# Order of load requests in layer 0's in-projection: modulation blocks 11 and 16 asked for ahead of the weight items they stood behind

### Which function is being tuned?

```python
mp = jnp.split(jax.nn.silu(c_ctx) @ mod_w[l] + mod_b[l], 6, axis=-1)
ms = jnp.split((jax.nn.silu(c) @ mod_w[l] + mod_b[l])[:, None, :], 6, axis=-1)
...
def token_mixers(h, p, rope=None, ctx=None):
    proj = jnp.einsum('btd,dn->btn', h, p['w_in'])
    ...   # attention, short convolution, RWKV-7, Fourier mixing
```

### What was edited?

Two requests change places with a `win` item in SyncE's program. Block 11 is asked for before item 2, not after it, and block 16 before item 4. Each request keeps its wait, so item 2 now stands behind block 11's wait (the matmuls of block 10), and item 4 behind block 16's (the matmuls of block 15). No bytes, no buffers and no instructions of another engine change.

```diff
                 load_mod(SUB_FIRST)
                 load(("win", l, 1))
-                load_mod(SUB_FIRST + 1, SUB_FIRST + 2)
+                load_mod(*range(SUB_FIRST + 1, SUB_FIRST + 4))
                 load(("win", l, 2))
-                load_mod(*range(SUB_FIRST + 3, SUB_FIRST + EARLY_TILES))
+                load_mod(*range(SUB_FIRST + 4, EARLY_AFTER_QKV))
                 load(("win", l, 3))
-                load_mod(EARLY_AFTER_QKV)
+                load_mod(EARLY_AFTER_QKV, EARLY_AFTER_QKV + 1)
                 load(("win", l, 4))
-                load_mod(*range(EARLY_AFTER_QKV + 1, SUB_LATE))
+                load_mod(*range(EARLY_AFTER_QKV + 2, SUB_LATE))
```

### What did one profiled run look like?

One profiled execution on the slowest core, in us unless ns is written; L12 is line 12 of the kernel. 1 busy time (PEld: TensorE's weight loads), 2 busy tenths in 40 slices (PEclk: granted clock), 3 DMA queues, 4 the chain that ended last, 5 costly groups with the idle time before them and its releaser, 6 DMA issues.

```text
span 2154.0 us, 49919 instructions
## 1 busy us (share of the span) xinstructions
PE 2004.7 (93%) x21362; PEld 1833.3 (85%) x21362; DVE 1148.5 (53%) x2290; ACT 768.2 (36%) x1332; POOL 355.1 (16%) x413
## 2 busy tenths in 40 slices
PE   4999998889999999999899898889889999999995
PEld 3888688876899999999899688886689899899995
DVE  3202755453767666764502565443566666666664
ACT  4331443431521122121622344331344454444542
POOL 2233315510000000000233225430000101010110
PEclk8999989999999999999999989999899999999998
DMA  9343020000244433442122020000266576566675
GB/s 341 118 141 117 6 79 7 5 3 25 93 157 157 157 106 130 157 157 99 46 79 81 3 78 10 4 4 1 100 230 211 196 229 223 182 215 222 201 226 184
DMA packets 180438, 257.32 MB, mean 119 GB/s; under 512 B 9168, under 2 KB 119200, under 8 KB 180032
## 3 DMA queue, kind: packets, MB, share of 16 engines
q1 hardware_dynamic: 175216, 237.84, 31.8%
q0 software_dynamic: 4992, 16.13, 3.1%
HBM read 239.79 MB, written 16.78 MB: 119 GB/s over the span
## 4 chain that ended last, share of the span: by engine, by line
PE 82%; DVE 9%; issue 3%; DMA 2%; ACT 2%; SPq 1%; POOL 0%; DVEq 0%; POOLq 0%; ACTq 0%
PE bank L1105 58%; PE bank L1433 9%; PE bank L1676 6%; PE bank L1422 1%; PE bank L1374 1%; PE bank L1010 1%; PE bank L1052 1%; DMA arena<-in_mod_w 1%; DVE arena L2821 1%; DVE arena L2765 1%; PE bank L1399 1%; DMA ring<-in_w_in 1%; DVE arena L2717 1%; PE bank L1362 1%; SPq L902 1%
## 5 line engine op out<-in xcount | busy, mean ns | idle before, releaser
L1105 PE MATMUL bank<-g_hi,w_hi 128*128 128x224 f32 (+1 forms) x1376 | 393.6, 286 | 10.1 <-issue 6.2
L1105 PE MATMUL bank<-g_lo,w_hi 128*128 128x224 f32 (+1 forms) x1376 | 391.6, 285 | 0.0
L1105 PE MATMUL bank<-g_hi,w_lo 128*128 128x224 f32 (+1 forms) x1376 | 390.9, 284 | 0.0
L2557 DVE TENSOR_TENSOR w_lo<-ring,w_hi 128x1024 fp32r<-128x1024 f32 x192 | 232.3, 1224 | 132.7 <-ACT w_hi L2233 122.9
L1105 PE MATMUL bank<-proj 128*128 128x320 f32 (+1 forms) x1184 | 283.5, 327 | 18.5 <-DVE proj L2294 18.5
L1433 PE MATMUL bank<-arena 64*64 64x64 f32 (+1 forms) x8640 | 262.7, 227 | 32.5 <-issue 17.9
L1433 PEld LDWEIGHTS bank<-arena 64*64 64x64 f32 x8640 | 247.2, 134 | 47.3 <-issue 23.7
L1105 PEld LDWEIGHTS bank<-g_hi,w_hi 128*128 128x128 f32 x1376 | 264.5, 192 | 12.7 <-issue 7.4
L1105 PEld LDWEIGHTS bank<-g_lo,w_hi 128*128 128x128 f32 x1376 | 264.5, 192 | 0.2
L1105 PEld LDWEIGHTS bank<-g_hi,w_lo 128*128 128x128 f32 x1376 | 264.5, 192 | 0.0
L2233 ACT ACTIVATE w_hi<-ring 128x1024 fp32r<-128x1024 f32 x192 | 201.7, 1057 | 128.1 <-PE bank L1105 113.8
(11 more groups left out here) (311 smaller groups left out, 2989.4 us busy)
## 6 DMA issues: line engine op xcount, KB each, us to landing
ring<-in_moe_w SPq DMA_DIRECT2D x100, 1024.0 KB, 7.1
ring<-in_ffn_w SPq DMA_DIRECT2D x30, 1024.0 KB, 9.3
ring<-in_mod_w SPq DMA_DIRECT2D x28, 1024.0 KB, 6.3
arena<-in_mod_w SPq DMA_DIRECT2D x20, 1024.0 KB, 9.8
ring<-in_w_in SPq DMA_DIRECT2D x20, 1024.0 KB, 7.4
ring<-in_w_out SPq DMA_DIRECT2D x8, 1024.0 KB, 8.4
ring<-in_dft SPq DMA_DIRECT2D x4, 1024.0 KB, 6.5
ring<-in_ffn_w SPq DMA_DIRECT2D x4, 768.0 KB, 6.6
```

Source lines behind the costliest of these rows:

```text
L1105: ins = mm(out, lhs[x], rhs[y], start=(first and i == 0), stop=(last and i == 2))
L2557: v.tensor_tensor(dst[1], src, f32(dst[0]), ALU.subtract).then_inc(s_lo2, 1)
```

### How long did it take before?

| what | before |
|---|---|
| time, median of 3 runs (lowest to highest) | 2155.08 us (2153.41 to 2157.78) |
| the profiled execution, its own time / its span | 2155.78 us / 2154.0 us |
| TensorE matmuls busy (share of the span) | 2004.7 us (93%) |
| chain that ended last: PE / DVE / issue / DMA | 82% / 9% / 3% / 2% |
| block 11: request, time to landing | 86.77 us, 10.43 us |
| block 16: request, time to landing | 155.09 us, 10.55 us |
| granted TensorE clock, 86.7 to 94.0 / 97.2 to 98.9 / 98.9 to 107.0 us | 1.00 / 0.62 / 0.87 |
| granted TensorE clock, 165.7 to 167.5 / 167.5 to 175.5 / 177.0 to 184.0 us | 0.55 / 0.89 / 1.00 |
| next use of the `win` item asked for just ahead of block 11 / 16 | unit 8 (tile loop of q, k, v, from 125.6 us) / unit 16 (fifth tile of the second eight) |

### What did the forecast say?

TensorE was taken as the bound, stopped by late blocks 11 and 16. Idle 6.0, short matmuls 1.4 and tiles 1.8 us sum to 9.3 us, nearly all reaching the end: 2146.0 us, range 2143.5 to 2150.5.

### Did it help?

The kernel needs nearly the same time, 0.33% less.

| | before | after |
|---|---|---|
| time, median of 10 runs each (lowest to highest) | 2154.36 us (2151.47 to 2163.21) | 2149.22 us (2139.59 to 2153.57) |
| ratio, after to before | | 0.9967, 95% interval 0.9951 to 0.9983 |
| the profiled execution, its own time / its span | 2155.78 / 2154.0 us | 2149.37 / 2147.6 us |

The ratio is 7.1 us of 2154.36, with 3.7 to 10.6 us as its interval. The kernel is faster.

A forecast was written before the change was run, and what follows sets the result against it.

The forecast's parts named there:

- The main cause: Before blocks 11 and 16: put ahead of 2 MB, both land some 2 us early, ending TensorE's 2.95 and 3.07 us idle.
- The sum: TensorE around blocks 11 and 16: idle 6.0, short matmuls 1.4 and tiles 1.8 us saved, together 9.3 us.
- slow short matmuls: Sixteen short matmuls behind each stop: 1.63 and 1.79 us where 1.00 is usual, 1.4 us to be saved.
- slow tiles: Tiles behind those short matmuls: 8.23 and 8.09 us where 7.24 is usual, 1.8 us to be saved.
- The idle part: TensorE's waits before blocks 11 and 16: 2.95 + 3.07 = 6.0 us to be saved.
- The clock term: Lower granted clock behind both stops: short matmuls 1.4 us and tiles 1.8 us to be saved.
- The queue served in order: SyncE's requests: served in order, as item 2's first half landed in 5.2 us with 2 MB more behind it.
- The weight items: Items 2 and 4 behind the moved blocks: land 2 to 4 us later, costing ScalarE idle time only.
- Blocks 12 and 17: Blocks queued behind the rest of an item: still land an estimated 2 us before use.
- The forecast's strongest case against itself: Later items put blocks 12 and 17 or units 8 and 16's splitting on path: two 5 us stops, about 2157 us; slower: 0.03.
- nearly all of the gain: Stretch behind TensorE's last projection tile: nearly all of 9.3 us reaches the end, less a small part for VectorE and ScalarE waits.

### Why was the prediction right?

**The outcome.** The forecast was 2146.0 us, within 2143.5 to 2150.5, and most likely faster by over 0.2%. The first set of runs gave 2149.22 us and a ratio of 0.9967, a second set of the same kernel 2144.93 us and 0.9961. The two sets lie 3.2 us above and 1.1 us below the forecast, so how near the single number comes is in part luck.

**The main cause, as forecast.** Two 1 MB modulation blocks stood behind 2 MB of projection weights in SyncE's queue and landed 10.4 and 10.6 us after their requests, while TensorE wanted them after 7.5 us. Asked for first, they landed in 5.2 and 5.4 us, TensorE stopped no more, and the projection stage became 9.40 us shorter (154.36 to 144.96 us). The new order with both blocks made to land after some 10.4 us again, by a second load, took 2154.98 us, as before the change (ratio 1.0008, 0.9991 to 1.0024), with a projection stage of 154.23 us: the landing time of the blocks alone carries the gain.

**The sum held: 9.3 us forecast, 9.40 measured in the stage.** Its terms were 6.0 us of idle time, 1.4 us of slow short matmuls and 1.8 us of slow tiles, all read from the same trace of before against which the 9.40 us are measured. Each block is a cost of its own: with block 11 alone moved the stage was 4.82 us shorter, with block 16 alone 4.91 us. The idle part was 2.85 to 3.33 us a stop wherever the blocks landed after some 10.5 us. The part from the clock, what the short matmuls and the tile behind them took above the usual 8.24 us, was 1.4 to 1.7 us behind seven of eight such stops and 2.88 us behind the eighth, block 16's in a second trace of the kernel before. That execution's stage took 155.60 us, 10.6 us more than the changed kernel's. So the forecast's 3.2 us of clock for both stops is what most stops show, but not a fixed price.

**The clock term, by its rows.** In the 1.7 us behind the first stop of the kernel before, the granted clock was 0.62; behind stops of over 8 us (both blocks loaded twice in the old order) it was 0.50, the lower level of 1.2 GHz, for the whole of the short matmuls. In the changed kernel it was 1.00, 2.4 GHz, over the same instructions. The longer stops cost 2.4 and 2.8 us of clock each. The Trainium skill, "TensorE: Matmul & The Clock Gate", section "Part 1: The HAM clock gate (the "warmup" mystery)", says that a gate lets TensorE run at 1.2 or 2.4 GHz by how busy it has been; the rows behind these stops agree. In layer 0's mixers they do not: behind a stop of 1.74 us one trace had TensorE busy for 13.00 of 13 us at 0.50, and another, behind the same stop, for 11.79 of 13 us at 1.00. There the measurement decides.

**The queue served in order.** The forecast read this from an item whose first half landed in 5.2 us while 2 MB more were asked for behind it. With the block in front, it landed in 5.2 us, and the item's halves in 8.8 and 10.7 us. The Trainium skill, "DMA: Bandwidth & Descriptors", section "Queues, rings and completion order", has each DMA engine take a ring's descriptors in their order, though it warns that completion need not follow it; the order of the landings here agrees with the first part.

**A size that was off.** The weight items were to land 2 to 4 us later. Item 2's second half landed 99.3 us into the execution against 93.2 before, and, as the matmuls ahead of both ended 0.8 us later in that execution, that is 5.3 us later; item 4's came 3.9 us later. It cost nothing on the path: ScalarE was idle 7.6 us for item 2, and TensorE used it first at 121.87 us without a wait. In a kernel where both items came later still (the blocks loaded twice in the new order), ScalarE was idle 11.3 us for item 2, and the projection stage was no longer than before. Blocks 12 and 17, behind part of an item, landed 1.5 and 1.7 us before their use, where 2 us were forecast. The forecast's strongest case against itself, new stops before these two blocks and a time of about 2157 us, did not come, but this margin is the thinnest.

**What reached the end.** The forecast let nearly all of the gain through. The first pair of traces seemed to say otherwise: the projection stage was 9.4 us shorter, but the stretch from its end to the dense channel mixer 3.4 us longer, and the whole execution only 6.4 us shorter. A second trace of the kernel before, nothing edited, took 339.8 us over that stretch where the first took 335.3, while the changed kernel took 338.7 and 337.5. So a loss of 3.4 us lies within the scatter, and no new wait behind the projection is shown. In the other direction, a stage made 12.2 us longer, with both blocks loaded twice in the old order, raised the time by 13.6 us (9.9 to 17.0). The two ratios of the changed kernel stand for 7.1 us (3.7 to 10.6) and 8.4 us (4.5 to 12.5); both hold 9.4 us, and both lie below it. Neither rules out a loss of 1 to 3 us behind, and that stays open.

### What carries over to other kernels?

When an engine waits for a small load that was requested in good time, look at what stands ahead of it in the same queue: a large request that TensorE did not need for another 30 us could be moved behind it here without a cost to the time. Check that the small request's own wait doesn't hold the large one past its use, by the engine that uses it first. Count the slower clock behind a stop of TensorE as well: here seven stops of about 3 us cost 4.3 to 4.7 us each, and one 6.2 us. Before explaining a gain that fades between two traces, take a second trace of the same kernel: here two executions of one kernel differed by 4.5 us in 335.

### What did the runs show of the hardware that was not expected?

- The price of a stop's slow clock is not fixed. Behind seven of eight stops of 2.85 to 3.33 us, the short matmuls and the tile took 9.67 to 9.89 us together, against 8.24 us at a granted clock of 1.00; behind the eighth, the 3.33 us one, they took 11.12 us. Behind stops of over 8 us it was 10.68 and 11.05 us.
- A stop of 1.74 us was followed by a long stretch at the lower clock, in layer 0's mixers, where TensorE waits that long for VectorE. In seven of eight traces the granted clock then fell to 0.50 for some 12 to 13 us, in one of them with TensorE busy for 13.00 us of 13.00. In the eighth, behind the same 1.74 us, it stayed at 1.00, and the next phase came 3.3 to 5.0 us sooner. What decides between the two was not found.
